# The skip term of a long-convolution filter: from an fp32 diagonal product to an fp32r product over 33 rows

## The diff under test

The diagonal tiles are gone. The skip term is one fp32r product over 33 rows: the moving operand `brow` holds the bias rounded to fp32r in rows 0 to 31 and what the rounding lost in row 32; the stationary operand `zflag` holds the zero-lag indicators of every block in rows 0 and 32 and zeros between. In the first nine blocks only lag 0 of the block can be the zero lag, so one column of indicators is used there, and 128 in the last three. ScalarE makes both operands once, ahead of the loop, and VectorE the low row.

```diff
+PB = 9
+ZROW = PB + (NB - PB) * 128
-        ldiag = [at(f"ldiag{s}", P, R0 + 6144 + 512 * s) for s in range(2)]
+        zrow = at("zrow", ZROW, 210304, parts=33)
+        zflag = at("zflag", ZROW, R0 + 14336, F32R, parts=33)
+        brow = at("brow", HW, R0 + 6144, F32R, parts=33)
...
+            load(zrow[:, :], A["zrow"], rows_in)
...
-                pe.wait_ge(lag_ready, n + 1)
-                mm(bank(0), cols(hst, n, P), w3[:, :], start=True, stop=False)
-                mm(bank(0), ldiag[n % 2][:, :], fbias[:, :], start=False, stop=True).then_inc(kgen_mm, 1)
+                if n == 0:
+                    pe.wait_ge(lag_ready, 3)
+                mm(bank(0), cols(hst, n, P), w3[:, :], start=True, stop=True)
+                a, m = (n, 1) if n < PB else (PB + (n - PB) * P, P)
+                mm(bank(0)[0:m, :], zflag[:, a:a + m], brow[:, :], start=False, stop=True, skip_group_check=True
+                   ).then_inc(kgen_mm, 1)
...
-            def lag_diagonal(n):
-
-                if n == 0:
-                    act.wait_ge(ring_used, 2)
-                    act.wait_ge(con_in, 32)
-                if n >= 2:
-                    act.wait_ge(kgen_mm, n - 1)
-                fn(ldiag[n % 2][:, :], ident[:, :], ACT.Identity, scale=par("lag0", n)).then_inc(lag_ready, 1)
+            def skip_rows():
+
+                act.wait_ge(ring_used, R_X0 + CT)
+                fn(brow[:, :], fbias[0:33, :], ACT.Copy).then_inc(lag_ready, 1)
+                fn(zflag[:, :], zrow[:, :], ACT.Copy).then_inc(lag_ready, 1)
...
             decay(0)
-            lag_diagonal(0)
+            skip_rows()
             query_latent_out()
             gate_middle()
             for n in range(NB + 1):
-                if n + 1 < NB:
-                    lag_diagonal(n + 1)
                 if n:
                     spectrum_out(n - 1)
...
+            dve.wait_ge(lag_ready, 1)
+            tt(brow[32:33, :], fbias[32:33, :], brow[32:33, :].bitcast(F32), ALU.subtract).then_inc(lag_ready, 1)
...
+def zero_rows(zero):
+
+    row = np.zeros((33, ZROW), np.float32)
+    row[0] = row[32] = np.concatenate([zero[0, 0:PB], zero[:, PB:].T.reshape(-1)])
+    return row
```

More of the change, by code:

```diff
@@ L660, in filter_spectrum @@
                 if n == 0:
-                    pe.wait_ge(rows_in, 96)
+                    pe.wait_ge(rows_in, 112)
                     pe.wait_ge(kvn_ready, 2)
@@ L1122, in decay @@
                 else:
-                    act.wait_ge(rows_in, 96)
+                    act.wait_ge(rows_in, 112)
                     act.wait_ge(rot_done, 1)
                 fn(dec[:, :], delta[:, :], ACT.Exp, scale=par("negt", n)).then_inc(dec_ready, 1)
-            def lag_diagonal(n):
-                if n == 0:
-                    act.wait_ge(ring_used, 2)
-                    act.wait_ge(con_in, 32)
-                if n >= 2:
-                    act.wait_ge(kgen_mm, n - 1)
-                fn(ldiag[n % 2][:, :], ident[:, :], ACT.Identity, scale=par("lag0", n)).then_inc(lag_ready, 1)
+            def skip_rows():
+                act.wait_ge(ring_used, R_X0 + CT)
+                fn(brow[:, :], fbias[0:33, :], ACT.Copy).then_inc(lag_ready, 1)
+                fn(zflag[:, :], zrow[:, :], ACT.Copy).then_inc(lag_ready, 1)
             def values_out(t):
@@ L1609, in _ @@
             ts(krss[:, :], krss[:, :], QK * EPS, None, ALU.add, ALU.bypass).then_inc(rot_step, 1)
-            dve.wait_ge(rows_in, 96)
+            dve.wait_ge(rows_in, 112)
             dve.wait_ge(ropek_in, 16)
@@ L2053 @@
                      "xo": own_columns(p["x_prompt"], p["x_sample"], core),
-                     "po": by_rows(np.ascontiguousarray(ple.T)), "ropeo": own.reshape(P, 128)})
+                     "zrow": zero_rows(zero), "po": by_rows(np.ascontiguousarray(ple.T)), "ropeo": own.reshape(P, 128)})
     maps = [{k: np.ascontiguousarray(v) for k, v in m.items()} for m in maps]
```

## The program it belongs to

```python
def _hyena(hy, conv_w, conv_b, filt_w1, ..., filt_bias):
    u = _short_conv(hy, conv_w, conv_b)
    x0, x1, v = jnp.split(u, HY_STREAMS, axis=-1)
    h_fwd, h_bwd = _hyena_filters(L, filt_w1, ...)      # (L, 512) each: h @ filt_w3, times exp(-t * delta)
    kern = jnp.concatenate([h_fwd, h_bwd[::-1]], axis=0)
    kf = jnp.fft.rfft(kern, axis=0)
    z = (v * x1).astype(F32)
    zf = jnp.fft.rfft(z, n=2 * L, axis=1)
    y = jnp.fft.irfft(zf * kf[None], n=2 * L, axis=1)[:, :L] + z * filt_bias
    return x0 * y
```

## Baseline

| | |
|---|---|
| median of 3 runs | 507.89 us (507.37 to 508.42) |
| profiled execution | 502.72 us, span of its slowest core 500.9 us |
| TensorE (PE) busy | 478.2 us, 95% of the span |
| VectorE (DVE) busy | 335.3 us, 67% |
| ScalarE (ACT) busy | 268.0 us, 53% |
| GpSimd (POOL) busy | 111.4 us, 22% |
| filter blocks, first to last start on TensorE | 180.34 to 265.60 us |

### Profiler output for the unedited kernel

One profiled execution on the slowest core, in us unless ns is written; L12 is line 12 of the kernel. 1 busy time (PEld: TensorE's weight loads), 2 busy tenths in 40 slices (PEclk: granted clock), 3 DMA queues, 4 the chain that ended last, 5 costly groups with the idle time before them and its releaser, 6 DMA issues. The chain is left out here.

```text
span 500.9 us, 7394 instructions; the slowest of 8 cores (498.2 to 500.9 us)
## 1 busy us (share of the span) xinstructions
PE 478.2 (95%) x2918; PEld 406.1 (81%) x2918; DVE 335.3 (67%) x406; ACT 268.0 (53%) x462; POOL 111.4 (22%) x79
## 2 busy tenths in 40 slices
PE   0999999999999999999989999999999999999996
PEld 0687787888899955545445999999999999999996
DVE  2470688825353438899984556666999987676765
ACT  3596542412214579888875021353666666555553
POOL 0000220000000144879793410031322222000000
PEclk9999999999999999999998899999999999999999
DMA  8999711202051200000002910307986998888801
GB/s 201 317 299 263 215 44 41 94 1 84 1 136 75 90 1 0 1 1 2 1 0 58 302 75 2 127 1 237 299 275 209 288 288 260 265 248 266 236 33 52
DMA packets 19226, 67.48 MB, mean 135 GB/s; under 512 B 2583, under 2 KB 3543, under 8 KB 18936
## 3 DMA queue, kind: packets, MB, share of 16 engines
q1 hardware_dynamic: 19192, 67.01, 43.6%
HBM read 66.35 MB, written 0.66 MB: 134 GB/s over the span
## 5 line engine op out<-in xcount | busy, mean ns | idle before, releaser
L1477 DVE TENSOR_TENSOR wsl<-ring,wsh 128x1024 fp32r<-128x1024 f32 x69 | 90.7, 1337 | 22.6 <-ACT wsh L1239 22.4
L1239 ACT ACTIVATE wsh<-ring 128x1024 fp32r<-128x1024 f32 x69 | 72.8, 1057 | 36.5 <-PE ps L911 36.5
L910 PE MATMUL ps<-xwp,wsh 128*128 128x320 f32 x256 | 66.4, 347 | 0.0
L910 PE MATMUL ps<-hidp,wsh 128*128 128x320 f32 x256 | 66.1, 346 | 0.0
L559 PE MATMUL ps<-XH,wh 128*128 128x512 f32 (+1 forms) x192 | 51.0, 375 | 12.2 <-ACT wh L1068 11.4
L911 PE MATMUL ps<-xwp,wsl 128*128 128x160 f32 x256 | 60.4, 236 | 0.0
L911 PE MATMUL ps<-hidp,wsl 128*128 128x160 f32 x256 | 60.4, 236 | 0.0
L1402 POOL TENSOR_TENSOR Y<-Y,prod 128x512 f32<-128x512 f32 (+1 forms) x30 | 48.7, 1638 | 19.9 <-DVE prod L1477 18.4
L559 PEld LDWEIGHTS ps<-XH,wh 128*128 128x128 f32 x192 | 32.6, 192 | 21.1 <-issue 14.2
L911 PEld LDWEIGHTS ps<-xwp,wsl 128*128 128x128 f32 x256 | 48.9, 191 | 0.0
L559 PE MATMUL ps<-XL,wh 128*128 128x512 f32 (+1 forms) x192 | 48.9, 363 | 0.0
(11 more groups left out here) (241 smaller groups left out, 969.1 us busy)
## 6 DMA issues: line engine op xcount, KB each, us to landing
ring<-ring SPq DMA_DIRECT2D x81, 512.0 KB, 5.9
xraw<-xT SPq DMA_DIRECT2D x8, 640.0 KB, 12.0
xtok<-xtok SPq DMA_DIRECT2D x10, 512.0 KB, 8.5
ring<-wz SPq DMA_DIRECT2D x8, 512.0 KB, 9.0
early<-ring SPq DMA_DIRECT2D x3, 512.0 KB, 6.3
wql<-wql SPq DMA_DIRECT2D x1, 1024.0 KB, 5.9
plew<-plew SPq DMA_DIRECT2D x1, 1024.0 KB, 14.2
fmask<-mask SPq DMA_DIRECT2D x2, 384.0 KB, 12.2
```

The source lines that it names most:

```text
L910: mm(out, cols(wsh[i % SPLIT], k, P), moving, start=k0 + k == 0, stop=k0 + k == last)
L1239: fn(wsh[i % SPLIT][:, :], raw_tile(r)[:, :], ACT.Copy).then_inc(ws_hi, 1)
L1477: return V_.tensor_tensor(out, a, b, op)
```

## Timing with the edit

The edit saved 0.77% of the run time.

The kernel after takes 503.32 us (median of 4 runs, 502.97 to 504.42), the kernel before 507.63 us (4 runs, 507.20 to 508.42): ratio 0.9923, 95% interval 0.9909 to 0.9936, 4.3 us less. The profiled execution after is one of its timed runs (502.97 us, span 501.2). That of before took 502.72 us, less than any of its four timed runs, so the two spans cannot be subtracted; the stage that the change touches can be.

What follows compares the result with a forecast made beforehand. TensorE was taken to bound the filter rounds first, VectorE afterwards. Of 7.4 us saved on TensorE, 2.2 early, 0.4 middle, 0.3 and 0.6 at the end should arrive, 3.5 us in all: 504.4 us, between 502.4 and 507.0.

Steps and rivals of the forecast that it cites:

- the new product at 0.24 us, 0.62 saved a block: Skip product on TensorE: fp32r at 0.24 us instead of fp32 at 0.86, 7.4 us over twelve blocks.
- few rows do not matter: Skip product on TensorE: zeros and few rows leave its cost unchanged, since as many columns stream.
- The early rounds: Up to about 206 us: four blocks on TensorE's path save 2.5 us, of which ScalarE may keep 0.3; 2.2 counted.
- The middle: Seven middle blocks: VectorE is full and takes back nearly everything; 0.4 us remains.
- The end: End of the filter rounds: the chain loses the last diagonal, 0.29 us, and 0.62 us of the last skip product.
- The start was not delayed: Before block 0: two copies and one subtraction, 0.6 us each, hide behind the query latents' products; first block not later.
- The sum: Whole kernel: 2.2 + 0.4 + 0.3 + 0.6 = 3.5 us saved; what follows is TensorE-bound and moves with it.
- The rival: VectorE-bound rounds: more TensorE idling brings low clock earlier and oftener, eats the gain, ends near 509.2 us; chance of slower 0.06.

Runs made afterwards that it cites:

- the repeat of after: The kernel after, unchanged, profiled and timed anew in one job with the kernel before: 502.12 us against 502.97, ratio 0.9984.

## Looking back

### Why the prediction came out right, and where its sum was wrong

Forecast were 504.4 us (502.4 to 507.0) and a gain of 3.5 us; measured were 503.3 us and 4.3 us less. The direction and the mechanism hold: TensorE's product is shorter where TensorE holds the pace. But the terms were too large, and chance filled the gap: the change saves 1.6 to 2.2 us in the stretch that it touches, and when both kernels were timed together later, the gain was 0.85 us (502.12 against 502.97 us, ratio 0.9984, 0.9968 to 1.0000).

**Main cause.** The skip product on TensorE fell from an fp32 to an fp32r product, and the section of a round that holds it, from the product with `w3` to the transposes of the keys, went from 3.10 to 2.77 us. With that, the stage from the first filter block to the prompt scores takes 96.25 and 96.45 us in two profiles, and 98.4 and 98.0 before (medians of eight cores): 1.6 to 2.2 us. Where the product stayed fp32 and ScalarE was relieved all the same, the section took 3.4 us and the stage 99.3 and 99.8 us, so no gain is left without a cheap product. With the short product and ScalarE's eleven diagonal tiles put back, the eleventh filter block, counted from the first, started 1.0 us earlier than before, and without the tiles 1.6 us earlier: the product alone brings 1.0 us of these 1.6, and ScalarE's relief the other 0.6, because with the short product ScalarE (9.97 of 10 us busy) is what TensorE waits for. What the relief would bring at the old price of the product is not measured; TensorE was busy for all of the same 10 us there, so little can have been waiting.

**The step that failed: the new product at 0.24 us, 0.62 saved a block.** Measured are 0.33 saved. The weights of the 33-row product were loaded 0.5 us later than those of a 128-row product in its place, only when the 128-row product ahead had ended, and the load behind it came late as well; this costs 0.28 us a block. With the same operands on all 128 rows, 95 of them zeros, the section took 2.49 us and the stage 95.6. So "few rows do not matter" was wrong: few rows are dearer. The Trainium skill, in TensorEngine Tiling (Array Packing), section Key Properties, says that changing the tiling mode drains TensorE. Heights of 128, 64 and 32 rows are the modes in the list of the Trainium skill, in TensorEngine Tiling (Array Packing), section Available Configurations. The traces fit this, with 0.28 us for going there and back; they show the late loads and not the mode. An fp32 product of one stationary column on 128 rows paid about the same (3.41 against 3.10 us), an fp32r product of one column did not (2.49). The Trainium skill, in PSUM — Partial Sum Buffer, section The four PSUM rules, notes that float32r matmuls force the full column group, which would explain it.

**The early rounds: 2.2 us forecast, 1.3 measured** by block 4 (27.94 to 26.63 us from block 0). Four blocks at 0.33 us give exactly that. The forecast left ScalarE 0.3 us of this; it kept nothing because its own tiles were gone, and with them put back block 4 started 0.3 us later. The term was wrong by the price.

**The middle: 0.4 us forecast, 0.3 measured.** From block 4 to block 10 the kernel went from 49.35 to 49.08 us. VectorE is busy for 9.87 us of 10 before and after; in some rounds TensorE is ahead by another 0.3 us, and in two it gives that back waiting for VectorE.

**The end: 0.3 and 0.6 us forecast, 0.6 together measured** (17.65 to 17.06 us from block 10 to the sample scores), and this only at the lower clock. On the slowest core the chain up to the last round's products lost the diagonal's 0.29 us and 0.43 of the skip product, and gave 0.13 back right behind them. But the kernel before, too, took 17.05 us on each core whose clock stayed at 1.00 from 260 to 272 us, one of eight in the first profile and six of eight in the second. There the end of the rounds hangs on GpSimd's sums and the key norm behind them, and the change saves nothing from the eleventh block on.

**The start was not delayed**, as forecast: the copies on ScalarE took 0.61 and 0.52 us and VectorE's one row 0.68, all while TensorE worked on the query latents. Block 0 starts at 180.4 and 179.3 us in two profiles after, and at 179.4 and 180.4 before (medians of eight cores).

**The sum.** The terms measured give 2.2 us at the clock of the first profile and 1.6 at full clock, not 3.5, and the stage as profiled cannot hold the other 2.1 of the 4.3 us. Repeated on one chip, the kernel before alone took 508.65 us in one job and 502.97 in another, with mean granted clocks of 0.981 and 0.993; its 507.63 us of the first comparison lie between them, while its profiled execution, at 0.992, took 502.72. In the second job the mean over the cores was 1.9 us lower after than before. The clock in the first four runs of before isn't on record beside those of after (0.985), so that it made the surplus is likely and not shown. That the time fell into the forecast range is luck.

**The rival, that more idle time brings the low clock earlier and oftener, did not act as feared.** TensorE's idle time from 250 to 260 us doubled, from 0.62 to 1.26 us of 10, and the granted clock stayed at 1.00 (2.4 GHz); the window from 260 to 272 us has 0.86 on the slowest core of both kernels. In the job that ran both side by side the mean clock was 0.995 after and 0.993 before.

### What to carry to other kernels

A small product between full ones is not priced by its columns alone: compare the distance between its neighbours, and give it the height, and in fp32 the width, of the products around it, with zeros for padding if need be. Taking time from the engine that sets the pace hands the pace to the next full one, so relieve both, or count only what the second leaves. And before a difference of 1% is believed, lay the stage that changed side by side on all cores, and time both kernels together: here the stage said 2 us and the common job 0.85 when the first medians said 4.3.

### What the runs showed of the hardware

- A height of 33 rows among products of 128 costs 0.28 us an excursion in fp32r with one stationary column (2.77 against 2.49 us), and 0.39 us in fp32 with 128 columns (2.57 against 2.18). One stationary column among 128 costs 0.31 in fp32 on 128 rows (3.41 against 3.10) and nothing in fp32r (2.49). The two do not add up: 33 rows and one column together took 3.40 in fp32.
- The granted clock of one and the same kernel on one chip differed between two jobs, 0.981 and 0.993 as the mean over cores and runs, and the time by 5.7 us, more than this change is worth.
- Where the clock falls moves. In the first profile of before, seven of eight cores had 0.86 from 260 to 272 us; in the repeat of after the slowest core ran those rounds at full clock, block 10 to 11 in 6.35 us instead of 7.58, and the scores got 0.66:

```profile
275.00:285.00 10.00, 9.22 (x53) 9.04 (x52) 3.45 (x7) 0.60 (x1) 4.41 (x3) 0.66 0.99 308
```

- With TensorE at full clock the chain at the end of the rounds leaves it: in the repeat of after it runs through GpSimd's sums and the power that the key norm waits for, so that the last skip products are not on it. From block 10 to the sample scores it is 17.05 us there, and as much in the kernel before at full clock. The chain of waits in the repeat of after:

```profile
255.48 2.36 POOL Y L1405
...
257.98 2.50 POOL Y L1405 x2
260.48 1.61 POOL rk L1402
...
262.37 1.77 ACT kf L1165 x7
```
